# Two groups of scores kept in SBUF, and fetched rows handled one value group later, in an fp32 expert kernel on one core

## What was changed

The scores of the last two u groups to be computed are no longer stored to DRAM and read back: ACT writes their GELU straight into `s_in`. So that these are the groups with which the v stage begins, the u tiles are laid out in another order (groups 2 to 31, then 0 and 1). ACT waits for the gates' stores four GELU rows earlier (before tile 60), since `s_in` lies in their buffer. `load_group` loads only the gates for groups 0 and 1, and `weigh` waits for the staged scores there. Besides, the fetched rows move by one group: value group g handles the slots of group g-1, so group 0 handles none, and behind group 31 stand the two scores, the GELU, the factor and the two adds of slot group 31. POOL's first fetch stands behind the first two v tiles. The first and last groups are written out, so the loops make 14 rounds and not 15.

```diff
+KEPT_GROUPS = 2
+STORED_TILES = AHEAD_TILES - 2 * KEPT_GROUPS
...
-            fetch(0)
             for tile in (weighing, weighing + 1):
                 low_tile(tile)
-            fetch(1)
+            fetch(0)
             for g in range(1, GROUPS):
-                if g + 1 < GROUPS:
-                    fetch(g + 1)
+                fetch(g)
                 for tile in range(v_tile(g - 1) + 2, v_tile(g) + 2):
                     low_tile(tile)
...
-                        if n >= 2:
+                        if 2 <= n < STORED_TILES:
...
-                    c_st.up(act.activation(stage[:, n % 2, e, :], banks[e][:, 0:DENSE], ACT.Gelu))
+                    target = stage[:, n % 2, e, :]
+                    if n >= STORED_TILES:
+                        target = s_in[:, (n - STORED_TILES) // 2, 2 * (n % 2) + e, :]
+                    c_st.up(act.activation(target, banks[e][:, 0:DENSE], ACT.Gelu))
...
-                    c_st.held()
-                    act.dma_start(s_store[target], stage[:, n % 2]).then_inc(s_stored[n % 2], 16)
+                    if n < STORED_TILES:
+                        target = n if i is None else act.snap(i * 2 + n)
+                        c_st.held()
+                        act.dma_start(s_store[target], stage[:, n % 2]).then_inc(s_stored[n % 2], 16)
...
+                    if g < KEPT_GROUPS:
+                        return
                     act.dma_start(s_in[:, g % 2].rearrange("p (a e) t -> p a (e t)", a=2),
...
                         if e == EG - 1 and g > 0:
-                            gelu_fetched(g, i)
+                            gelu_fetched(g - 1, i)
...
+                    if n == STORED_TILES and row % 2 == 0:
+                        for b in range(2):
+                            act.wait_ge(stored[b], gates_stored_of(b))
...
                 early_step(0)
-                gelu_fetched(0)
                 for b in range(2):
-                    act.wait_ge(s_stored[b], 16 * GROUPS)
-                looped((GROUPS - 2) // 2, 1, early_step)
+                    act.wait_ge(s_stored[b], 16 * (STORED_TILES // 2))
+                early_step(1)
+                looped((GROUPS - 4) // 2, 2, early_step)
+                early_step(GROUPS - 2)
                 early_step(GROUPS - 1)
+                gelu_fetched(GROUPS - 1)
...
-                        dve.wait_ge(sem(f"s_landed{slot}"), there if i is None else i * 16 + there)
+                        if g < KEPT_GROUPS:
+                            dve.wait_ge(sem("s_staged"), 2 * STORED_TILES + EG * (g + 1))
+                        else:
+                            loaded = 16 * ((g - KEPT_GROUPS) // 2 + 1)
+                            dve.wait_ge(sem(f"s_landed{slot}"), loaded if i is None else i * 16 + loaded)
...
-                            score_fetched(g, e, i)
-                    factor_fetched(g, i)
-                    for j in range(PER_GROUP):
-                        add_fetched(g, j)
+                            if g > 0:
+                                score_fetched(g - 1, e, i)
+                    if g > 0:
+                        add_group(g - 1, i)
...
                 early_group(0)
-                looped((GROUPS - 2) // 2, 1, early_group)
+                early_group(1)
+                looped((GROUPS - 4) // 2, 2, early_group)
+                early_group(GROUPS - 2)
                 early_group(GROUPS - 1)
+                for j in range(PER_GROUP):
+                    score_fetched(GROUPS - 1, j)
+                add_group(GROUPS - 1)
```

More of the change, by code:

```diff
@@ L378, in build @@
         rows = nc.dram_tensor("rows", [2, TT * 2 * GH, P], F32, kind="Internal").ap()
-        s_store = nc.dram_tensor("s_store", [AHEAD_TILES, NKEYS, 2, DENSE], F32, kind="Internal").ap()
+        s_store = nc.dram_tensor("s_store", [STORED_TILES, NKEYS, 2, DENSE], F32, kind="Internal").ap()
         squares = [sq_ffn, sq_mix, sq_ffn, sq_ffn, sq_mix, sq_ffn, sq_second, sq_experts]
@@ L1167, in stage_row @@
                         act.wait_ge(tile_used, TABLE_AT + n + 1 if i is None else i * 2 + (TABLE_AT + n + 1))
-                    c_st.up(act.activation(stage[:, n % 2, e, :], banks[e][:, 0:DENSE], ACT.Gelu))
+                    target = stage[:, n % 2, e, :]
+                    if n >= STORED_TILES:
+                        target = s_in[:, (n - STORED_TILES) // 2, 2 * (n % 2) + e, :]
+                    c_st.up(act.activation(target, banks[e][:, 0:DENSE], ACT.Gelu))
                 def store_tile(n, i=None):
-                    target = n if i is None else act.snap(i * 2 + n)
-                    c_st.held()
-                    act.dma_start(s_store[target], stage[:, n % 2]).then_inc(s_stored[n % 2], 16)
+                    if n < STORED_TILES:
+                        target = n if i is None else act.snap(i * 2 + n)
+                        c_st.held()
+                        act.dma_start(s_store[target], stage[:, n % 2]).then_inc(s_stored[n % 2], 16)
                     split_hi(TABLE_AT + n + 2, i)
@@ L1243, in load_group @@
                     source = g if i is None else act.snap(i * 2 + g)
-                    tile = 2 * g if i is None else act.snap(i * 4 + 2 * g)
+                    tile = 2 * (g - KEPT_GROUPS) if i is None else act.snap(i * 4 + 2 * (g - KEPT_GROUPS))
                     if g >= 2 or i is not None:
@@ L1301, in experts @@
                     if row == 2 * (AHEAD_TILES - WINDOW_AT) - 3:
-                        for b in range(2):
-                            act.wait_ge(stored[b], gates_stored_of(b))
                         load_group(0)
@@ L3106, in add_fetched, with add_group @@
                                                      ALU.mult, ALU.add))
+                def add_group(g, i=None):
+                    factor_fetched(g, i)
+                    for j in range(PER_GROUP):
+                        add_fetched(g, j)
                 in_two = lambda ap: ap.rearrange("p (a t) -> p a t", a=2)
@@ L3276, in lay_out @@
     v = a["peer_v_2"][0].reshape(GROUPS, EG, P, 2, 4, P).transpose(0, 3, 2, 1, 4, 5).reshape(GROUPS, 2, P, TILE * P)
-    tiles += [*u, *v]
+    tiles += [*u[KEPT_GROUPS:], *u[:KEPT_GROUPS], *v]
     second = np.zeros((P, 108), np.float32)
```

## The program it belongs to

```python
def _peer(h, w_q, sub_keys, u_tab, v_tab):
    t = h.reshape(-1, d)                         # 512 tokens, d = 1024
    ...
    best, pos = lax.top_k(cand, PEER_TOPK)       # 8 heads x 16 of 16384 experts a token
    idx = jnp.take_along_axis(cand_idx, pos, axis=-1)
    gate = jax.nn.softmax(best, axis=-1)
    def block_fn(args):
        tb, ib, gb = args
        u = u_tab[ib]
        act = jax.nn.gelu(jnp.einsum("td,thkd->thk", tb, u).astype(jnp.float32), approximate=False)
        vv = v_tab[ib]
        return jnp.einsum("thk,thkd->td", (gb * act).astype(vv.dtype), vv)
```

## Where the time went without the edit

| | us |
|---|---|
| median of 3 runs (3893.44 to 3897.62) | 3894.67 |
| the profiled execution | 3893.74 |
| its span in the profile | 3891.9 |
| PE busy | 3771.2 (97%) |
| DVE busy | 2111.6 (54%) |
| ACT busy | 1399.0 (36%) |
| POOL busy | 1978.0 (51%) |

### Its profile

One profiled execution on the slowest core, in us unless ns is written; L12 is line 12 of the kernel. 1 busy time (PEld: TensorE's weight loads), 2 busy tenths in 40 slices (PEclk: granted clock), 3 DMA queues, 4 the chain that ended last, 5 costly groups with the idle time before them and its releaser, 6 DMA issues.

```text
span 3891.9 us, 57381 instructions
## 1 busy us (share of the span) xinstructions
PE 3771.2 (97%) x21920; PEld 3290.5 (85%) x21920; DVE 2111.6 (54%) x3552; ACT 1399.0 (36%) x2131; POOL 1978.0 (51%) x1520
## 2 busy tenths in 40 slices
PE   8999999999999999999999978999999987999998
PEld 7888778888888887788877767889999987999998
DVE  3212555220322056432124855439899968999997
ACT  4222253222322133432232433334477722333332
POOL 4444424444444442444443322546644465888885
PEclk9999999999999999999999988999999998999999
DMA  3222212222222221222223210234456699888885
GB/s 140 97 97 100 77 64 98 97 97 97 95 94 94 104 88 58 92 92 97 98 103 76 44 36 24 99 108 157 154 206 209 226 381 357 326 319 324 323 319 189
DMA packets 160292, 570.02 MB, mean 146 GB/s; under 512 B 19456, under 2 KB 85248, under 8 KB 105344
## 3 DMA queue, kind: packets, MB, share of 16 engines
q1 hardware_dynamic: 49392, 351.29, 25.7%
q10 hardware_dynamic: 96912, 115.76, 8.7%
q0 software_dynamic: 13824, 100.67, 6.3%
HBM read 510.93 MB, written 56.66 MB: 146 GB/s over the span
## 4 chain that ended last, share of the span: by engine, by line
issue 34%; POOL 26%; PE 24%; DVE 13%; ACT 1%; ACTq 1%; DMA 0%; POOLq 0%; DVEq 0%
POOL w_lo L563 25%; PE bank L1362 7%; PE bank L1364 7%; PE bank L1363 7%; DVE g_buf L3043 3%; DVE hot_parts L3025 2%; DVE hot_first L3026 1%; DVE hot_parts L3031 1%; DVE bank L3126 1%; DVE late_factor L3122 1%; DVE fetched L3116 1%; POOL fetched L657 1%; ACT w_hi L730 1%; DVE gk L2601 0%; PE bank L1904 0%
## 5 line engine op out<-in xcount | busy, mean ns | idle before, releaser
L563 POOL TENSOR_TENSOR w_lo<-raw,w_hi 128x512 fp32r<-128x512 f32 x1324 | 1807.6, 1396 | 1722.4 <-ACT w_hi L730 1695.0
L1362 PE MATMUL bank<-h_hi,w_hi 128*128 128x512 f32 (+1 forms) x3232 | 1235.9, 382 | 35.8 <-POOL w_lo L563 22.9
L1363 PE MATMUL bank<-h_lo,w_hi 128*128 128x512 f32 (+1 forms) x3232 | 1222.1, 378 | 0.0
L1364 PE MATMUL bank<-h_hi,w_lo 128*128 128x512 f32 (+1 forms) x3232 | 1222.1, 378 | 0.0
L730 ACT ACTIVATE w_hi<-raw 128x2048 fp32r<-128x2048 f32 x331 | 632.7, 1911 | 832.0 <-PE bank L1364 765.4
L1362 PEld LDWEIGHTS bank<-h_hi,w_hi 128*128 128x128 f32 x3232 | 609.9, 189 | 132.5 <-POOL w_lo L563 34.1
L1363 PEld LDWEIGHTS bank<-h_lo,w_hi 128*128 128x128 f32 x3232 | 610.1, 189 | 89.7 <-issue 3.4
L1364 PEld LDWEIGHTS bank<-h_hi,w_lo 128*128 128x128 f32 x3232 | 609.4, 189 | 88.8
L1362 PE MATMUL bank<-w_mix_hi,w_hi 128*128 128x416 f32 x1024 | 363.3, 355 | 16.0 <-DVE w_mix_lo L3071 15.0
L1364 PE MATMUL bank<-w_mix_hi,w_lo 128*128 128x416 f32 x1024 | 361.8, 353 | 0.0
L1363 PE MATMUL bank<-w_mix_lo,w_hi 128*128 128x416 f32 x1024 | 358.9, 350 | 0.0
(11 more groups left out here) (430 smaller groups left out, 4416.4 us busy)
## 6 DMA issues: line engine op xcount, KB each, us to landing
raw<-weights SPq DMA_DIRECT2D x331, 1024.0 KB, 4.8
s_store<-stage ACTq DMA_DIRECT2D x64, 416.0 KB, 4.7
g_store<-g_buf ACTq DMA_DIRECT2D x8, 3328.0 KB, 15.4
g_in<-g_store ACTq DMA_DIRECT2D x32, 832.0 KB, 6.7
s_in<-s_store ACTq DMA_DIRECT2D x32, 832.0 KB, 8.2
x<-x_in SPq DMA_DIRECT2D x4, 512.0 KB, 8.5
out<-x SPq DMA_DIRECT2D x8, 256.0 KB, 2.2
q_mask<-rows ACTq DMA_DIRECT2D x6, 256.0 KB, 4.3
```

Of the source, the lines that this page charges most:

```text
L563: pool.tensor_tensor(w_lo[:, slot, cols], raw[:, slot, cols], w_hi[:, slot, cols].bitcast(F32), ALU.subtract).then_inc(lo_written, 1)
L1362: pe.matmul(out_ap, w_hi[:, slot, cols], m_hi, start=start, stop=False)
L1363: pe.matmul(out_ap, w_hi[:, slot, cols], m_lo, start=False, stop=False)
L1364: return pe.matmul(out_ap, w_lo[:, slot, cols], m_hi, start=False, stop=stop)
```

## Measured

Run time stayed within half a per cent, up by 0.17%.

Measured side by side, the changed kernel takes 3902.99 us at the median of 17 runs (3899.41 to 3906.95), the kernel before 3895.98 (17 runs, 3891.94 to 3899.56). The ratio is 1.0017, with a 95% interval from 1.001 to 1.0024: 7.0 us slower, against 6.7 forecast (the time forecast was 3901.4 us). The ratio is inside the 0.2% that the prediction called no change; its interval excludes 1 and reaches a little beyond 0.2%.

The account below looks back on a forecast made before the run. PE was taken to bound the kernel, busy 97% of the span, so only what delays PE counts. Start -4.3, stall +8.7 and slow clock +2.3 sum to +6.7 us, hence 3901.4 us, range 3892 to 3908.

Parts of the forecast that it names:

- The start: Start of the v stage: kept scores and lighter traffic bring the first v product to 3281.8, a gain of 4.3 us.
- The collision: Group 0: DVE's operations run beside POOL's pieces, one at 1.35, three at 1.57, two at 0.6 us once POOL is done.
- Two of its signs: Signs of being right at the start: group 0's weighed released by the gates, not scores; first v matmul near 3282.
- The fourth rival: Start: kept scores do nothing, since gates come no earlier than scores did; +11 us, 3905.7; shares 0.32 with the factor held.
- Inside the v stage: Middle of the v stage: same order with other numbers, costed at nothing; the waits could shift it by 4 to 4.5 us.
- The cover named for group 1: Group 1: even with fetches landing in 12 us, DVE finishes by about 3297, and PE needs it near 3302.
- The end: Behind slot group 30's adds: two scores, GELU, factor, two adds take 9.04 us beside POOL; PE stands 8.7 us.
- the 0.36 us of room: End of the v stage: before the change the last add ends at 3857.68 and PE uses fetched_sum at 3858.04.
- the second rival: End: slot group 31's factor is held until POOL's last piece, 2.9 us on top; up to 3905.5; shares 0.32 with the fourth.
- The clock: After the stall at the end: PE runs slowly, 14 matmuls at a granted clock of 0.50, 2.3 us more.
- Cheap collisions: Both ends: DVE finds gaps between POOL's pieces, start gains 7.9, end costs 5.1 and 1.5 of clock; -1.3 us, chance 0.13.
- The hidden end: End: costs nothing, so only the start's gain is left, 3890.4, or 3886.8 with 7.9 gained; chance 0.05.

Follow-up runs that it names:

- pool_held: Changed kernel, but POOL holds the second v tile's w_lo until group 0's w_mix_lo are written, the last tile's until the last fetched row is added; ratio to before 1.0.
- end_hidden: Changed kernel, but PE does the fetched_sum and late_sum products of the first five banks only behind the fifth's value products; ratio to the kernel before 0.9989.
- shift_alone: Kernel before with only the fetched rows handled one value group later, all scores still through DRAM; ratio to the kernel before 1.0021.
- both_mended: Changed kernel with late fetched_sum products as in end_hidden, and POOL's second v tile w_lo held behind the first two fetches; 3886.5 us against 3894.5 before.
- kept_alone: Kernel before with only two groups' scores kept in SBUF, fetched rows in their own group as before; ratio to the kernel before 0.9992.
- early_gates: both_mended with group 0's gates loaded six GELU rows earlier and ACT's first two chain operations ahead of the last GELU; ratio to the kernel before 0.9978.

## Looking back

### Why the prediction was right, and where it was right by luck

**What bounds the kernel.** Held. The v stage kept its pace, and all that moved lies at its two ends.

**The start: -4.3 forecast, -4.65 measured.** The collision held in its structure and size: 1.35, three at 1.57 and two at 0.6 were forecast, 1.32, 1.53, 1.65, 1.53, 0.58 and 0.59 came. pool_held shows that POOL is its cause. The step ahead of it failed: DVE was to weigh when the gates land, 2.1 us after the last u product (3272.8 against 3270.73). It weighed 1.3 us before that product, with no idle time, behind its own copy of `late_sum`; the gates, which landed in 4.5 us and not 6.7, were there at 3272.0. The two products then took 2.97 us beside POOL's first tile and not 1.1, a collision that the forecast does not have. That these two errors cost nothing was luck: ACT's `w_hi` of the second tile, which the prediction did price, set the first `w_mix_lo` in any case (3.18 us after the last u product, 3.47 forecast). The forecast also counted the lighter traffic and the missing scores without saying which part of the change they belong to; the fetches and the missing scores are the shift's, and its share, 2.92, is more than the 1.69 of the kept scores. Two of its signs failed as written: no gates released `weighed`, and the first v product came at 3284.83, not near 3282, because this execution was 3.36 us late before. The fourth rival (the kept scores do nothing) falls with 13.70.

**Inside the v stage: nothing forecast, +0.45 measured.** The cover named for group 1 was there: its last `w_mix_lo` ended at 3300.78, 5 us before PE went on with group 1. In pool_held, where the first fetch came 7.5 us later against the first v product, it was gone and PE stood 2.14. The 0.45 are the clock's: PE's 21st v product came 6.66 us after the first, where it took 6.05 before (before, then after):

```profile
3292.17 0.35 PE L1364 MATMUL bank<-w_mix_hi,w_lo 128*128 128x416 f32 x1
...
3291.49 0.35 PE L1373 MATMUL bank<-w_mix_hi,w_lo 128*128 128x416 f32 x1
```

That is +0.61, 17 matmuls at half the clock instead of 13, and the rest of the stage is 0.16 us shorter. The change does not account for the 17: end_hidden, with the same start, has 8, and the nine traces have 8 to 17 in no order of the stall's length.

**The end: a stall of 8.7 forecast, 9.60 measured.** The five steps took 9.14 us from the adds of slot group 30 where 9.04 were forecast, but two errors cancel: both scores were lengthened (2.28, 2.27), not one, and the second add ran free of POOL (3.57 for two, not 4.40). Most of the miss, 0.76 us, is the 0.36 us of room: it was read as fixed, and became -0.40. The adds came later because the last `w_mix_lo` was held: 6.38 us for two, against 3.28 for the two before the change:

```profile
3849.60 3.28 DVE L3071 TENSOR_TENSOR w_mix_lo<-weighed,w_mix_hi 128x416 fp32r<-128x416 f32 x2
```

It is the second rival's mechanism, an operation held for the whole of POOL's tile, one step earlier than feared; the factor itself took 0.86. Nor is it one execution's chance: the last `w_mix_lo` is held in shift_alone, end_hidden and both_mended as well, and neither before nor in kept_alone; but in pool_held and early_gates, which have the shift too, it is not.

**The clock: 2.3 forecast, 2.27 measured.** At a granted clock of 0.50, the lower of its two levels (1.2 GHz), as after the stall in the earlier trace rows. PE's stretch from the first `fetched_sum` product to its last product with `w_lo` holds 2.22 of it (21.02 us against 18.80). The bound of 2.6 that the range used rests on no row.

**The rivals.** Cheap collisions fall with the 1.3 to 2.3 us rows; pool_held shows what they would have been worth, 6.6 us with its own step ahead of group 1 still in it. The hidden end was given 0.05 because PE's order didn't allow it. With that order changed it came true: 4.3 us under before were forecast for it, and end_hidden has 4.3 (0.8 to 7.8).

**The rule weighed.** The same DVE operation took 0.59 us without POOL's pieces and 1.32 to 1.65 with them, when only POOL's start had been moved. That agrees with the Trainium skill, GPSIMD Engine Reference, section 1 (Specifications), by which DVE operations with two SBUF inputs contend with POOL. The collision was worth about 7.5 us here, 3.68 at the start and 3.8 at the end.

### What to carry to other kernels

Price the two ends of a pipelined stage apart from its middle: a step moved one round later was free here in every round but the last, where its whole length stands in the open unless the consumer's wait moves too. When a transfer is taken away, look which engines were idle behind it, since they now run beside something; holding POOL back for some 4 us at the start gave 3.68 us on top of the change's 4.65. A wait that ends last in one execution may be second in the next, so read a margin of under 2 us from several traces before building on it.

### What the runs showed of the hardware

What a collision with POOL's pieces costs DVE is nearly the same for a short operation and a long one, so it is to be counted by operations. Between the changed kernel and pool_held, `w_mix_lo` and products of 0.59 us got 0.73 to 1.07 us longer, scores of 1.22 us 1.05 and 1.06, and the factor of 0.16 us 0.70.

DVE is sometimes not slowed but stopped. In the changed kernel one `w_mix_lo` began at 3849.01 and lasted 5.75 us, while POOL's four pieces ran beside it (DVE, POOL):

```profile
3849.01 5.75 DVE L3084 TENSOR_TENSOR w_mix_lo<-weighed,w_mix_hi 128x416 fp32r<-128x416 f32 x1
...
3849.28 5.02 POOL L565 TENSOR_TENSOR w_lo<-raw,w_hi 128x512 fp32r<-128x512 f32 x4
```

POOL's pieces took 1.25 us each, as if alone, and DVE got through only after the last; in the other collisions both engines were slowed (POOL's four took 5.97 to 7.22). Ten or eleven of the 128 `w_mix_lo` in each of the nine traces are held so, for 5.7 us, 94 in all. Each of them had begun 0.18 to 0.29 us ahead of the first of the four pieces, and no other `w_mix_lo` was running at such a moment. Of the products, scores and adds that were (91, 179 and 179), none was held. What sets `w_mix_lo` apart was not tried.

PE's granted clock fell to 0.50 after an idle time of 5.16 us, and it had stayed at 1.00 after 3.15. PE's row in pool_held, ahead of the 13 matmuls in 4.10 us shown there:

```profile
3862.18 0.69 PE L2246 MATMUL bank<-both_slots,fetched_sum 128*128 128x64 f32 x2 [5.16 <-DVE fetched_sum L3121]
```
